# Buffer counts, buffer addresses and one gather schedule in a hybrid encoder step on Trainium2

**Profiler page.** One profiled execution on the slowest core, in us unless ns is written; L12 is line 12 of the kernel. 1 busy time (PEld: TensorE's weight loads), 2 busy tenths in 40 slices (PEclk: granted clock), 3 DMA queues, 4 the chain that ended last, 5 costly groups with the idle time before them and its releaser, 6 DMA issues.

```text
span 3858.4 us, 38314 instructions
## 1 busy us (share of the span) xinstructions
PE 2545.4 (66%) x13285; PEld 1580.7 (41%) x13285; DVE 2394.6 (62%) x5992; ACT 581.1 (15%) x1103; POOL 2121.5 (55%) x2206
## 2 busy tenths in 40 slices
PE   7658768578688758966684789686754433243565
PEld 6547656356456326744450455454521100020122
DVE  3377863876965866789577555787685445653201
ACT  2112221112221012322110122121100000000000
POOL 0023532355654675566557655766467677766763
PEclk9878879779889778978896889888875655565678
DMA  5158967599999999999999999999999999999996
GB/s 196 68 203 320 333 206 249 195 360 371 394 331 410 377 375 399 391 368 363 399 389 357 409 395 388 405 371 409 386 379 384 409 410 409 409 395 392 397 409 271
DMA packets 377360, 1357.88 MB, mean 352 GB/s; under 512 B 42952, under 2 KB 45648, under 8 KB 377168
## 3 DMA queue, kind: packets, MB, share of 16 engines
q0 software_dynamic: 313344, 1140.99, 76.6%
q1 hardware_dynamic: 51648, 186.24, 12.8%
q10 hardware_dynamic: 12176, 28.19, 1.9%
HBM read 1341.03 MB, written 13.97 MB: 351 GB/s over the span
## 4 chain that ended last, share of the span: by engine, by line
DMA 19%; PE 18%; POOL 13%; issue 6%; DVE 5%; ACT 1%; DVEq 0%; ACTq 0%; POOLq 0%
DMA ring<-peer_v,idxT 18%; POOL ring L720 13%; PE ybank L1443 6%; PE abank L1110 3%; PE abank L1095 3%; DVE ring L1934 2%; DMA ring<-peer_u,idx 1%; PE bbank L1327 1%; PE bbank L1328 1%; PE bbank L1354 1%; PE abank L1260 1%; PE bbank L1343 0%; PE abank L1102 0%; PE abank L1269 0%; PE bbank L1076 0%
## 5 line engine op out<-in xcount | busy, mean ns | idle before, releaser
L1934 DVE CUSTOM_DVE_ANT_0 ring<-ring,xn 128x1024 f32<-128x1024 f32 x1088 | 1297.7, 1217 | 583.4 <-DMA ring<-peer_u,idx 572.8
L720 POOL DMA_INDIRECT ring<-peer_u,idx x1088 | 1045.2, 961 | 1008.7 <-PE ybank L1443 261.9
L720 POOL DMA_INDIRECT ring<-peer_v,idxT x1088 | 1067.0, 981 | 677.4 <-issue 278.0
L1443 PE MATMUL ybank<-ring,vst 128*32 128x512 f32 x4352 | 788.4, 815 | 951.8 <-DMA ring<-peer_v,idxT 923.6
L1443 PEld LDWEIGHTS ybank<-ring,vst 128*32 128x32 f32 x4352 | 116.6, 125 | 1397.9 <-issue 1392.3
L1095 PE MATMUL abank<-aT,wring 128*128 128x256 f32 (+1 forms) x2880 | 617.9, 376 | 14.1 <-ACT aT L1016 6.8
L1095 PEld LDWEIGHTS abank<-aT,wring 128*128 128x128 f32 x2880 | 528.2, 202 | 132.9 <-issue 47.0
L1110 PE MATMUL abank<-wring,aT 128*128 128x256 f32 x1152 | 265.0, 389 | 0.7 <-issue 0.7
L1110 PEld LDWEIGHTS abank<-wring,aT 128*128 128x128 f32 x1152 | 222.3, 195 | 53.7 <-issue 22.9
L1110 PE MATMUL abank<-wring,arena 128*128 128x256 f32 (+1 forms) x576 | 157.0, 433 | 3.0 <-DMA wring<-w_pieces 1.5
L1923 DVE TENSOR_TENSOR vst<-wT,unit 128x128 f32<-128x128 f32 (+1 forms) x288 | 80.4, 280 | 102.5 <-PE ybank L1443 100.5
(11 more groups left out here) (287 smaller groups left out, 2744.6 us busy)
## 6 DMA issues: line engine op xcount, KB each, us to landing
wring<-w_pieces SPq DMA_DIRECT2D x350, 512.0 KB, 6.8
ring<-peer_u,idx POOLq DMA_INDIRECT x1088
ring<-peer_v,idxT POOLq DMA_INDIRECT x1088
xp<-x_prompt ACTq DMA_DIRECT2D x8, 512.0 KB, 6.6
h_rows<-xp ACTq DMA_DIRECT2D x8, 512.0 KB, 7.9
h<-h_rows ACTq DMA_DIRECT2D x8, 512.0 KB, 6.7
out_y_prompt<-h ACTq DMA_DIRECT2D x8, 512.0 KB, 6.9
an<-x_prompt ACTq DMA_DIRECT2D x7, 512.0 KB, 6.5
```

Of the source, the lines that this page charges most:

```text
L720: pool.indirect_dma_start(out=ring[:, r, :], out_offset=None, in_=t["peer_" + kind], in_offset=bass.IndirectOffsetOnAxis(ap=where, axis=0) ...
L1443: last = pe.matmul(YB[g][at_row:at_row + QUAD, :], vst[:, slot, j, :], ring[:, r, 512 * g:512 * g + 512], start=(n // q == 0), stop=(n // ...
L1934: v.tensor_tensor_reduce(out=ring[:, r, :], in0=ring[:, r, :], in1=XN[:], scale=1.0, scalar=0.0, op0=ALU.mult, op1=ALU.add, accum_out=dots ...
```

**Old kernel.**

| | before |
|---|---|
| measured, median of 3 | 3863.55 us |
| the profiled execution's own time | 3860.16 us |
| its span | 3858.4 us |
| PE busy | 2545.4 us (66%) |
| VectorE busy | 2394.6 us (62%) |
| GpSimd busy | 2121.5 us (55%) |
| granted TensorE clock, mean | 0.787 |
| read from HBM, written | 1341.03 MB, 13.97 MB |
| packets of the gathers' queue | 313,344, 76.6% of 16 engines' span |
| packets of the SyncE queue | 51,648, 12.8% |
| chain that ended last | DMA 19%, PE 18%, POOL 13% |

**Task.**

```python
a = rmsnorm(h, norm_mix); z = a @ w_in
o_a = gdn_mixer(...)            # chunked gated DeltaNet, 4 heads x 128
o_b = fox_mixer(...)            # forgetting attention, 8 heads x 64
h = h + concat([o_a, o_b]) @ w_out
# peer, by blocks of 128 tokens, x = rmsnorm(h, norm_ffn):
q = x @ w_q;  s = einsum('thcd,cnd->thcn', q, keys)
#   top 16 of each half, then top 16 of the 16 x 16 sums -> e (expert ids), cv
gate = softmax(cv)
a = einsum('thkd,td->thk', take(u_tab, e), x)         # U rows
wgt = gate * gelu(a)
h = h + einsum('thk,thkd->td', wgt, take(v_tab, e))   # V rows
h = h + (p @ w_ple_proj) * sigmoid(rmsnorm(h, norm_ple) @ w_ple_gate)
y = rmsnorm(h, norm_final)
```

**Modification.** The ring of gather slots has eight rows of 4 KB a partition instead of ten, the ring of weight units six instead of four. The large buffers, both rings among them, are allocated ahead of the small ones, and all their sizes are multiples of 256 bytes. The V rows of tile 0 are gathered in half step 2 (all but the last eight, which stay for the first slots of half step 3), where 64 of them were in half step 2 and 56 in half step 3.

```diff
-WRING = 4
+WRING = 6
 UNIT = 1024
-RING = 10
+RING = 8
...
-        if _s in (2, 3):
-            _placed += spread(_vs(0, 0, 64) if _s == 2 else _vs(0, 64, P - OVER), range(HEAD, SLOTS), 2)
+        if _s == 2:
+            _placed += spread(_vs(0, 0, P - OVER), range(HEAD, SLOTS), 2)
...
-        _t = within(_s - 4)
-        if _t is not None and _t != SAMPLE:
+        _t = 0 if _s == 3 else within(_s - 4)
+        if _t is not None and _t != SAMPLE and (_t or _s == 3):
             _placed += spread(_vs(_t, P - OVER, P), range(HEAD), 2)
...
+        ring = sb("ring", [P, RING, D])
+        wring = sb("wring", [P, WRING, UNIT])
+        arena = sb("arena", [P, 48 * 256])
+        xp = sb("xp", [P, 2, D])
+        h2 = sb("h2", [P, D])
+        an = sb("an", [P, D])
+        g_ffn = sb("g_ffn", [P, D])
+        g_fin = sb("g_fin", [P, D])
+        kTc = sb("kTc", [P, HB // 2, SEQ])
+        vc = sb("vc", [P, TILES, HB * DHB])
+        aT = sb("aT", [P, DK, 2 * P])
+        fqT = sb("fqT", [P, HB, 2 * P])
+        aux = sb("aux", [P, SEQ])
+
         ident = sb("ident", [P, P])
...
         iota16 = sb("iota16", [P, TOP])
         eps = sb("eps", [P, 1])
         valid = sb("valid", [P, 1])
         sel = sb("sel", [P, HB])
         unit = sb("unit", [P, 2 * QUAD - 1])
...
-        wring = sb("wring", [P, WRING, UNIT])
-        ring = sb("ring", [P, RING, D])
```

More of the change, by code:

```diff
@@ L425, in build @@
         w_small, keysT = const("w_small", a=DK), const("keysT", a=2)
-        g_ffn = sb("g_ffn", [P, D])
-        g_fin = sb("g_fin", [P, D])
         iota16 = sb("iota16", [P, TOP])
@@ L432, in build @@
         unit = sb("unit", [P, 2 * QUAD - 1])
[L434 to L437, removed]
         halo = sb("halo", [P, CB, CW - 1])
@@ L440, in build @@
         zs = sb("zs", [P, 2, SMALL])
[L441 to L444, removed]
         y12 = sb("y12", [P, 2, 12])
@@ L471, in build @@
         vst = sb("vst", [P, VST, P // QUAD, QUAD])
-        arena = sb("arena", [P, 48 * 256])
         def part(kb, size, how=None, **shape):
```

**Estimate beforehand.** From 800 us on the DMA engines were taken to bound the kernel. 3863.6 less 75 and 40 (alignment) and 45 (tile 0's V rows), plus 10 (slots), gave about 3710 us, range 3620 to 3810.

**Outcome.** New time over old: 1.0325, so slower.

| | time, median | ratio to before, 95% interval |
|---|---|---|
| before | 3863.3 us | |
| after | 3986.2 us (3979.6 to 3996.3) | 1.0325 [1.0304, 1.0346] |

The change makes the kernel 123 us slower. The forecast was 3710 us, faster.

What follows compares the result with a forecast made beforehand.

Steps and rivals of the forecast that it cites:

- charged 10 us: Two slots fewer: a V row's 11.5 us hold late in the run is mostly queueing, which shrinks; 10 us lost.
- The alignment that was not there: Ring rows from 800 us on touch 16 blocks of 256 bytes, not 17: 75 us saved, then 40 us.
- Tile 0's V rows: 56 V gathers leave a full half step for one with DMA share about 0.7: about 45 us saved.
- The two extra weight units: Weight loads, whole kernel: two more units help little, as no large wait on a weight load shows.
- The way that was named for the slower end: Last stretch: no alignment gain, landing time is latency, 1.52 us a gather: about 3970 us; slower by over 0.2%, chance 0.08.
- the 40 in the sum: Last 1,058 us: GpSimd's 1.24 us a gather stops the alignment gain near 3 to 4%, 40 us saved.

**Why the prediction was wrong.**

**The main cause: two gather slots fewer, about 160 us.** With eight gather slots instead of ten and nothing else changed, the kernel took 4024.5 us instead of 3863.8; with nine it took 3916.8. The prediction charged 10 us, because it took the time from a gather's issue to the end of its use, 11.5 us, for queueing that shrinks with the slots. It read this where the DMA engines are full, late in the run, and there it was right: a gather takes 1.28 us with ten slots and with eight, and only the queue gets shorter (in the changed kernel the second V row of each pair is taken up 6.8 us after its issue instead of 9.6).

What it left out is what the long queue was for: landed rows wait in their slots, and GpSimd, which issues in order, stands still behind the oldest. Between 800 and 3200 us, with 128 packets of 4 KB counted to each gather, 3.7 rows on average lie landed and not yet used up with ten slots, and 3.0 with eight. Two gathers or fewer are then in flight for 8% of the time with ten slots and for 17% with eight; in 3200 to 3400 us that never happens, with either. The rate over 1200 to 1600 us fell from 387 to 359 GB/s.

Rows wait landed for two reasons. PE and VectorE have other work in their order; and the kernel takes V rows in groups, two at most places and four at 40 places, and frees a group's slots only when its last row has landed and been used. GpSimd's wait for PE to free a slot grew from 522 to 720 us, and row for row the groups of four weigh most in it. GpSimd's stalls at the slots of these 160 rows rose from 99 to 186 us, at those of the 928 rows in pairs from 205 to 282 us, and at those of the 1,088 U rows they stayed at 202 us. These sums count the idle time ahead of an issue above its usual 0.30 us. No run takes the groups apart, so how much of the 160 us smaller groups would save is not shown.

The loss can be followed by the start of the same gather in both kernels, numbered from 0. With eight slots number 512 starts 39 us later, number 1024 82 us later, and number 1664 135 us later (3247.64 against 3112.55 us). Over the next 256 gathers the lag stays at 136 us. It reaches 160 us at number 2048, in a stretch in which PE is idle for more than half of the time and takes V rows in groups of four and two: there at least it is not other work of PE that holds the slots.

By the shares of the DMA queues, the engines of the eight-slot kernel were idle for 10.9% of 4022 us, 438 us, against 8.5% of 3858 us, 328 us (rough figures, since full stretches count as up to 1.03). The other 50 us or so are longer packet times for the same packets, and why a packet takes longer there stays open. So does the part of the clock: PE's mean granted clock fell from 0.787 to 0.773, and its same 13,285 matmuls were busy for 2593 us instead of 2545. PE was also idle for longer, and no run separates what the lower clock adds to the loss from what the longer waits do to the clock.

**The warning was in view.** The profile before said that GpSimd had waited 522 us for PE and 386 us for VectorE. The prediction read this as queueing that shrinks with the slots. That holds for a wait while the DMA engines are full, not for one while a landed row lies in its slot. Of the 522 us, only 24 lie in the 300 us from 3100 on, the full stretch from which the prediction read.

**The alignment that was not there, 115 us expected and none got.** The prediction took large buffers whose sizes are multiples of 256 bytes for buffers that start on one. The built program puts the first buffer at byte 16512, 128 past a multiple of 256; the traces do not print addresses. In the kernel before, 170,336 bytes of buffers lay ahead of the ring, by their sizes in the code. So the ring moved only from 224 past a multiple (186848) to 128 past one. A row of 4 KB touches 17 blocks of 256 bytes in both. The late rate is 409 GB/s before and 408 after, the gather 1.28 us in both.

**The alignment when it is there, about 52 us.** With 128 bytes put ahead, so that the ring starts at 16640, and ten slots kept, the kernel took 3811.2 us, and the late rate was 420 GB/s. The direction of the prediction's term was right and its size was not: 16 blocks for 17 would be 5.9%, the rows show 2.5%, from 160 to 156 ns a row on each engine. GpSimd's own pace of 1.24 us a gather lies just under the 1.25 us measured, so it might have hidden a larger gain. But rows still land 8.9 us after issue with ten slots and 6.4 with eight, and that difference of two gathers says that the queue is still in front of the DMA engines. That they pay by the block of 256 is not shown. The Trainium skill, "DMA: Bandwidth & Descriptors", section "How a descriptor splits into AXI transactions", states that when a descriptor does not start on a 256 B boundary its first transaction starts at the boundary below, and the bytes before the start still cost beats of 32 B. This case agrees in direction, not in size. Counted as in that page's table, a 4 KB row is 128 beats when it starts on a boundary, 132 at 128 bytes past one and 135 at 224 past; that is an estimate of 3% and of 5%. The traces show 2.5% against either start, and no difference between the two (408 and 409 GB/s).

**Tile 0's V rows, 45 us expected and 22 measured.** Moving 56 gathers out of a full half step into the emptier one ahead of it (and the last eight one half step ahead), with nothing else changed, gave 3841.7 us. They fit there (the DMA share of 600 to 800 us rose from 0.67 to 0.89), but the half step that they left is then no longer bound by the DMA engines: its share fell from 0.97 to 0.88 in 800 to 1200 us, and GpSimd's wait for VectorE there rose from 75 to 161 us. A gather moved out of a stretch pays only until the next bound of that stretch.

**The two extra weight units, nothing.** Right as predicted: with eight gather slots, six units took 4023.2 us and four took 4024.5. No large wait on a weight load showed before, so loading them earlier buys nothing.

**The way that was named for the slower end.** The prediction gave 3970 us for it, near the measured 3986.2, but by 1.52 us a gather instead of 1.28 in the last stretch. Late in the run a gather still took 1.28 us. The number was close for a wrong reason, and partly by its arithmetic: 0.24 us more for each gather of the last 1,058 us, at 1.28 us each, is 198 us and not 150. In the same way, GpSimd's 1.24 us in place of 1.28 is 3.1% of these 1,058 us, 33 us and not the 40 in the sum.

**The sum of the parts.** The forecast was 277 us too low: 151 us of it are the slots, 115 the alignment and 23 tile 0's rows, 289 together, if the parts simply add. The ratio of eight slots with six units alone (1.0401) and that of tile 0's rows alone (0.9938) multiply to 1.0336, inside the interval of the whole change, 1.0304 to 1.0346. So the new order of the buffers by itself is worth nothing that can be measured, which here means less than some 15 us, if the parts do not act on each other.

**What to carry to other kernels.**

Size a ring of transfers by the stretches in which landed data waits in it, not by the one in which its consumers keep up: where the DMA engines are full, a shorter ring only shortens the queue, while elsewhere each slot is bridging time. Set it also against the largest group of rows that a consumer frees at once: here the first row of four held its slot until the last had landed and been used. Look up the address that a buffer gets before counting on its alignment; sizes that are multiples of 256 do not help when the first buffer does not start on one. And a gain in transfer rate pays only while transfers are the bound: the same alignment gave about 52 us with ten slots and 18 us with eight.

**What the hardware showed that was not expected.**

- Indirect gathers of 4 KB rows into buffers that start on a multiple of 256 bytes ran at 420 GB/s, and at 408 to 409 GB/s into buffers 128 or 224 bytes past one; 128 past is no better than 224 past.
- The value of a slot of this kernel's ring rises as there are fewer: 54 us for the tenth, 107 us for the ninth.
